# One fused model kernel: a new order at the begin, at the first head pair, at the passage to the output product, behind the last experts, in the embedding gate and ahead of the attention

## The chip, the cores and the metric

The kernel runs on one core of one Trainium2 chip, all in fp32. The metric is the device time of one execution in microseconds (us); before the change the median of three runs is 2388.33 (2387.68 to 2388.81). Lower is better.

## The reference

Two layers over x of 512 tokens by 1024. Layer 0 mixes with a gated delta rule (16 value heads of 128), layer 1 with latent attention (16 heads). Behind each mixer come 64 experts, two for each token, and a gate with an embedding p of 256:

```python
for i in range(DEPTH):
    h = rms_norm(x, norm_mix_g[i])
    if i % 2 == 0: x = x + gated_deltanet(h, ...)
    else:          x = x + mla_attention(h, cos, sin, ...)
    h = rms_norm(x, norm_ffn_g[i])
    x = x + hierarchical_moe(h, ...)      # 64 experts: 1024 -> 2*256 -> 1024, top 2 of a group
    gate = jax.nn.sigmoid(rms_norm(x, norm_ple_g[i]) @ ple_w_gate[i])
    x = x + (p[i] @ ple_w_proj[i]) * gate
return rms_norm(x, final_norm_g)
```

The attention starts with h @ w_in, of which 256 columns are a query part with an rms norm of its own, 128 a key and value part with another, and 64 a key part that is turned by the angles of the positions.

## The kernel before

Tokens lie in four tiles (T = 4) of 128 partitions; x stays in SBUF (`x_res`), its norm is turned into `hT` (features on partitions), `big` holds other rows, and the ring `g.w` has four buffers of 24 KB a partition in which all weights and most work tiles lie. A program is a list of stages. Each stage is a `Block` with one instruction list for each engine, in the order written; semaphores order the engines among themselves, and at the end of a stage all engines meet at a barrier. SyncE (`sp`) issues nearly all loads, in the order written, on one queue; ScalarE issues the experts' result rows, GpSimd the gathers.

The stages that the change touches:

- `stage_setup` (L97): SyncE loads x, six gains and the first weights (`load_first`) and waits for x and the gains. `stage_norm` (L174 is its block) makes rstd of all tiles, scales, turns and evicts them.
- `stage_delta`: eight head pairs. SyncE writes the running decays to DRAM element by element (L1760), asks for the weights of pair 1 (L1563) and then reads the decay rows of pair 0 back, broadcast over the partitions (L1755). The products of the next pair's input (L1808) fill TensorE's gaps. In the last pair the product of the first six heads with w_out stands in their place (L1840, `AHEAD`).
- `stage_out_route` (`project`, L1269): the other ten heads times w_out for each tile, four from `early_rows`, six from slots whose loads are issued in this stage (L1247), then the router.
- `stage_experts`: 16 passes of four experts. Gate and up (L369), the gather of the next pass's tokens (L353), down (L386). Expert 63 lies in `hT` and `last_down` from the beginning. SyncE loads each expert when its buffer is free. ScalarE copies the result (L466) and issues four row writes (L469).
- `stage_overflow`: blocks of experts with over 32 tokens; here none in layer 0 and one in layer 1 (L513, L521).
- `stage_ple`: gathers of the rows (L614) and their addition (L720); p turned (L654) and times w_proj (L624, 8 steps of 512 columns, copied by `take_p`, L680); x turned (L634) and times w_gate (L647, 8 steps); sigmoid (L708), product and sum (L735, L738), squares of the next norm (L684).
- `stage_norm` for layer 1, whose SyncE part loads the attention's input weights (`load_mla_in`), and `stage_mla_in` (L895, L899 products, L904 the turned key duplicated, L917 to L929 on ScalarE, L946 to L969 on DVE).

## Time and profile before

| what | us |
|---|---|
| median of 3 runs | 2388.33 |
| profiled execution | 2392.62 |
| its span | 2390.7 |

From the table of stages (us of the span, busy TensorE, DMA share, granted clock as a share of 2.4 GHz):

| stretch | what | length | PE busy | DMA share | clock |
|---|---|---|---|---|---|
| 0 to 33.2 | setup and first norm | 33.2 | 6.1 | 0.54 | 1.00 |
| 33.2 to 102.15 | gates, first pair's input | 69.0 | 59.1 | 0.67 | 0.83 |
| 102.15 to 666 | head pairs | 563.9 | 554.4 | 0.28 | 0.99 |
| 772 to 1233 | experts, layer 0 | 461.0 | 356.3 | 0.99 | 0.90 |
| 1233 to 1272 | their end | 39.0 | 16.9 | 0.76 | 0.75 |
| 1272 to 1292 | gate stage, first part | 20.0 | 19.3 | 0.62 | 0.81 |
| 1292 to 1350 | gate products | 58.0 | 57.6 | 0.00 | 1.00 |
| 1350 to 1366 | norm of layer 1 | 16.0 | 5.3 | 0.57 | 0.79 |
| 1366 to 1405 | attention's entry | 39.0 | 31.6 | 0.08 | 0.93 |
| 2270 to 2296 | overflow, layer 1 | 26.0 | 19.0 | 0.02 | 0.57 |

A timeline line has start, length, engine, source line, operation, what is written from what, the count of merged instructions, and in brackets how long the engine stood idle before and what released it. "SPq" and "ACTq" are DMA issues. A busy share is no bound by itself; what matters in a stage is which wait ends last.

### The profile page before, as it was taken

To read this page: it belongs to the slowest core of one execution; us is meant where nothing else is said; L and a number is where in the kernel's file an instruction comes from. 1 tells how busy PE (TensorE), PEld (TensorE's weight loads), DVE (VectorE), ACT (ScalarE), POOL (GpSimd) and SP (SyncE) were. 2 spreads that over 40 slices of the span, in tenths; PEclk is the share of its full clock that TensorE was granted. 3 is DMA by queue.
4 is the path that set the end of the run, shared out by engine and by line. 5 is a ranking of instruction groups with operands and counts; after the bars stand their busy time and mean duration, and the time that the engine had idled before them with its cause. 6 is when DMAs were issued, how large, how long until landed. Compare 5 with 4: busy or idle time off the path is not lost. (4 is left out here: it accounts for less than half of the span.)

```text
span 2390.7 us, 44722 instructions
## 1 busy us (share of the span) xinstructions
PE 2002.8 (84%) x17287; PEld 1345.1 (56%) x17287; DVE 781.9 (33%) x1992; ACT 494.9 (21%) x1058; POOL 91.5 (4%) x127
## 2 busy tenths in 40 slices
PE   5899999999987877777767889999978777777587
PEld 4366555666544766666653445554456666656353
DVE  1245555544412422121212335651034222222122
ACT  4332333333112000000003323330020000000022
POOL 1101111110100000000001000000000000000010
PEclk8999999999998988998888999999989999898779
DMA  3733233222144899999993211104159999999921
GB/s 92 64 76 78 51 77 68 53 60 76 27 188 158 345 421 424 424 422 424 424 389 146 54 46 27 33 22 163 53 220 420 423 423 423 424 424 422 380 73 44
DMA packets 192705, 511.63 MB, mean 214 GB/s; under 512 B 67440, under 2 KB 134896, under 8 KB 175856
## 3 DMA queue, kind: packets, MB, share of 16 engines
q1 hardware_dynamic: 165552, 485.14, 54.3%
q10 hardware_dynamic: 24768, 16.94, 2.2%
q0 software_dynamic: 2304, 8.39, 1.0%
q8 instruction: 60, 0.98, 0.2%
q14 instruction: 21, 0.17, 0.0%
HBM read 485.60 MB, written 24.81 MB: 213 GB/s over the span
## 5 line engine op out<-in xcount | busy, mean ns | idle before, releaser
L369 PE MATMUL bank<-w_ring,big 128*32 128x128 f32 x8064 | 298.0, 310 | 152.2 <-DMA w_ring<-in_moe_w_down 150.3
L369 PEld LDWEIGHTS bank<-w_ring,big 128*32 128x32 f32 x8064 | 261.1, 125 | 203.1 <-DMA w_ring<-in_moe_w_down 139.0
L1808 PE MATMUL bank<-hT,w_ring 128*128 128x512 f32 x768 | 345.6, 601 | 8.9 <-ACT big L2165 8.9
L353 PE MATMUL bank<-big 128*128 128x128 f32 x2048 | 287.5, 299 | 27.3 <-DVE dest_now L299 27.3
L353 PEld LDWEIGHTS bank<-big 128*128 128x128 f32 x2048 | 264.1, 209 | 57.0 <-issue 42.5
L1808 PEld LDWEIGHTS bank<-hT,w_ring 128*128 128x128 f32 x768 | 143.5, 192 | 170.9 <-issue 170.9
L425 DVE TENSOR_TENSOR um<-bank,half 128x128 f32<-128x128 f32 x128 | 37.3, 292 | 597.4 <-ACT sg L462 596.8
L1269 PE MATMUL bank<-w_ring,big 128*128 128x512 f32 x416 | 183.5, 602 | 6.9 <-PEq L1728 5.9
L386 PE MATMUL bank<-w_ring,hTe 128*32 128x256 f32 x2016 | 136.6, 389 | 46.3 <-DVE hTe L437 46.3
L466 ACT ACTIVATE y<-bank 128x256 f32<-128x256 f32 x128 | 49.2, 384 | 452.7 <-PE bank L386 445.2
L1269 PEld LDWEIGHTS bank<-w_ring,big 128*128 128x128 f32 x416 | 79.7, 193 | 106.4 <-issue 106.4
L462 ACT ACTIVATE sg<-bank 128x64 f32<-128x64 f32 x128 | 28.7, 224 | 451.4 <-PE bank L369 429.0
L647 PE MATMUL bank<-w_ring,hT 128*128 128x512 f32 x256 | 111.2, 592 | 0.0
L386 PEld LDWEIGHTS bank<-w_ring,hTe 128*32 128x32 f32 x2016 | 52.9, 110 | 85.9 <-DVE hTe L437 63.6
L647 PEld LDWEIGHTS bank<-w_ring,hT 128*128 128x128 f32 x256 | 48.2, 190 | 58.4 <-issue 58.4
L614 POOL DMA_INDIRECT big<-rows_out,dest x16 | 17.4, 1086 | 1595.7 <-POOLq L498 1591.5
L1976 DVE SCALAR_TENSOR_TENSOR w_ring<-bank,gdn_conv_w_now,w_ring 128x511 f32<-128x511 f32 (+2 forms) x96 | 71.0, 745 | 19.3 <-ACT w_ring L2149 17.0
L437 DVE COPY hTe<-bank 128x64 f32<-128x64 f32 x128 | 28.5, 223 | 111.6 <-PE bank L379 111.6
L379 PE MATMUL bank<-sel,h 128*128 128x64 f32 x256 | 48.5, 271 | 19.6 <-DVE h L430 19.5
L1365 DVE TENSOR_TENSOR x_res<-bank,x_res 128x512 f32<-128x512 f32 x16 | 11.1, 692 | 148.0 <-PE bank L1269 148.0
L379 PEld LDWEIGHTS bank<-sel,h 128*128 128x128 f32 x256 | 39.1, 193 | 28.3 <-DVE h L430 26.9
L1910 PEld LDWEIGHTS bank<-w_ring 128*128 128x128 f32 x384 | 47.0, 193 | 12.0 <-issue 12.0
(335 smaller groups left out, 2332.1 us busy)
## 6 DMA issues: line engine op xcount, KB each, us to landing
w_ring<-in_moe_w_gate_up SPq DMA_DIRECT2D x127, 2048.0 KB, 24.2
w_ring<-in_moe_w_down SPq DMA_DIRECT2D x127, 1024.0 KB, 24.0
rows_out<-y ACTq DMA_DIRECT2D x516, 32.0 KB, 5.5
w_ring<-in_gdn_w_in SPq DMA_DIRECT2D x16, 1024.0 KB, 6.8
w_ring<-in_gdn_w_in SPq DMA_DIRECT2D x16, 512.0 KB, 4.8
w_ring<-in_ple_w_gate SPq DMA_DIRECT2D x2, 4096.0 KB, 14.8
w_ring<-in_mla_w_out SPq DMA_DIRECT2D x12, 512.0 KB, 9.8
w_ring<-gdn_decay_rows SPq DMA_DIRECT2D x8, 512.0 KB, 9.8
```

The source lines that it names most:

```text
L353: last = pe.matmul(g.bank[k // 4][:, P * (k % 4):P * (k % 4 + 1)], dealt(g.xn[:, t, :])[:, k, :], m.sel[:, t, :], start=t == 0, stop=t == ...
L369: last = pe.matmul(g.bank[2 + j][32 * q:32 * q + 32, 0:P].rearrange("p (h c) -> p h c", h=2), m.xT[side][:, k, SLOTS * i:SLOTS * (i + 1)], ...
L379: pe.matmul(g.bank[4 + r][:, 0:2 * SLOTS], m.h2[r][:, :, :].rearrange("p h c -> p (h c)"), g.sel[:, :, :].rearrange("p i s -> p (i s)"), s ...
L386: last = pe.matmul(g.bank[6 + r][32 * q:32 * q + 32, 0:256], m.hTe[r][:, n, :], m.dn[j][:, n, 256 * q:256 * (q + 1)], start=n == 0, stop=n ...
L425: dve.tensor_tensor(m.um[j][:, :, :], g.bank[2 + j][:, 64:128].unsqueeze(1).to_broadcast([P, 2, 64]), g.half[:, :].unsqueeze(2).to_broadca ...
L462: act.activation(m.sg[j][:, :], g.bank[2 + j][:, 0:64], ACT.Silu).then_inc(S["sg"], 1)
L466: act.activation(m.y[j][:, :], g.bank[6 + j][:, 0:256], ACT.Copy).then_inc(S["y"], 1)
L647: last = pe.matmul(g.bank[n % 4][:, :], g.hT[:, k, t * P:(t + 1) * P], s.wg[:, k, 512 * h:512 * (h + 1)], start=k == 0, stop=k == KD - 1)
L1269: last = pe.matmul(g.bank[2 * t + n][:, :], oT[:, k, t * P:(t + 1) * P], w[:, 512 * n:512 * (n + 1)], start=k == done, stop=k == HEADS - 1)
L1808: last = pe.matmul(g.bank[PROJ[tile]][:, :], weights(tile)[:, k, :], g.hT[:, k, :], start=k == 0, stop=k == KD - 1)
L1910: last = pe.matmul(g.bank[5 + 2 * i][:, 64 * t:64 * (t + 1)], s.Tm[i][:, t, :], s.Wc[i][:, t, :], start=True, stop=True)
L1976: dve.scalar_tensor_tensor(out=c[:, lag:], in0=src[:, 0:SEQ - lag], scalar=cw[:, CONV - 1 - lag:CONV - lag], in1=c[:, lag:], op0=ALU.mult, ...
```

## The change

- Setup: x comes in four loads, one for each tile; the waits for x and gains move into the first norm.
- Delta: the first decay rows are read back ahead of the weights of pair 1. Behind the last pair, TensorE adds four more heads of tile 0 to banks 0 and 1, and `stage_out_route` leaves these out (`begun`).
- Experts: in the last pass the order is 60, 61, 63, 62. p and w_proj are loaded behind the down product of expert 59, the gate weights in eight loads behind the 62nd down product; their places in the ring move. The turn of p and the first two of its eight products (with their copies) move from `stage_ple` to the end of `stage_experts`. ScalarE's last pass stands outside its loop.
- Gate stage: six products of p instead of eight. In layer 0 it ends with the load of the attention's weights, and turns the new x for the next norm (`turn_next`, `take(t, 1)`), unscaled by rstd.
- Attention: `stage_norm` is gone for layer 1. `stage_mla_in` makes rstd itself. The keys get it through DRAM: 512 elements written, read back broadcast over partitions and multiplied into the table of cosines and sines. In the two inner norms it cancels but for epsilon, which is corrected.

```diff
@@ -96,18 +96,17 @@
 
 def stage_setup(nc, g, m, gd, a):
 
-    step, small, xin = g.sem("setup_step"), g.sem("small_loaded"), g.sem("x_loaded")
+    step = g.sem("setup_step")
     with nc.Block() as block:
         @block.sync
         def _(sp):
-            sp.dma_start(g.x[:, :, :], a["x"][0].rearrange("(t p) d -> p t d", p=P)).then_inc(xin, 16)
+            for t in range(T):
+                sp.dma_start(g.x[:, t, :], a["x"][0, t * P:(t + 1) * P, :]).then_inc(g.x_in[t], 16)
             for n, src in enumerate((a["norm_mix_g"], a["norm_ffn_g"], a["norm_ple_g"])):
                 for layer in range(2):
                     sp.dma_start(g.gains[:, 2 * n + layer, :],
-                                 src[layer].rearrange("(p k) -> p k", k=KD)).then_inc(small, 16)
+                                 src[layer].rearrange("(p k) -> p k", k=KD)).then_inc(g.gains_in, 16)
             load_first(sp, m, gd, a)
-            sp.wait_ge(small, 96)
-            sp.wait_ge(xin, 16)
...
+                    act.wait_ge(g.x_in[t], 16)
                     square_sums(act, g, t, g.big, sq)
...
@@ -310,6 +314,11 @@
     y_out = [g.sem(f"{tag}_y_out{i}") for i in range(2)]
     gcol = g.gains[:, 2 + layer, :]
     PASSES = EXPERTS // NBUF
+    s = ple_memory(g)
+
+    def place(it, i):
+
+        return (0, 1, 3, 2)[i] if is_int(it, PASSES - 1) else i
...
             load_turn(PASSES - 1, NBUF - 1)
+            sp.wait_ge(S["dn"], EXPERTS - NBUF)
+            load_ple_proj(sp, a, s, layer, m.ple_in[layer])
             sp.wait_ge(S["dn"], EXPERTS - NBUF + 1)
             sp.wait_ge(S["finished"], FINISHED[4])
             with sp.If(overflow_blocks(sp, m) > 0):
                 load_overflow(sp, m, a, layer, 0)
             sp.wait_ge(S["dn"], EXPERTS - NBUF + 2)
-            load_ple_proj(sp, a, ple_memory(g), layer, m.ple_in[layer])
-            sp.wait_ge(S["dn"], EXPERTS - 1)
-            ple_load(sp, a, g, layer, ple_w)
+            load_ple_gate(sp, a, s, layer, ple_w)
...
+                e = place(it, i)
+                return NBUF if e == NBUF - 1 and is_int(it, PASSES - 1) else e
...
             turn(PASSES - 1, 1)
+            turn_p(pe, g, m, s, layer, pp)
+            for n in range(2):
+                p_product(pe, g, s, pp, n)
...
             scalar_turn(act, 0)
-            with act.Fori(1, PASSES) as it:
+            with act.Fori(1, PASSES - 1) as it:
                 scalar_turn(act, it)
+            scalar_turn(act, PASSES - 1)
+            for k in range(2):
+                act.wait_ge(pp["p_turned"], k + 1)
+                act.activation(s.pT[:, k, :], g.bank[k][:, :], ACT.Copy).then_inc(pp["pT"], 1)
+            for n in range(2):
+                take_p(act, g, s, pp, n)
...
-    take = workspace(g, 1, 1)
-    s.p, s.pT, s.wp = take(T, PLE), take(2, SEQ), take(2, D)
-    s.proj = workspace(g, 0, 1)(T, D)
-    s.wg = workspace(g, 2, 2)(KD, D)
+    kept, proj = workspace(g, 3, 1), workspace(g, 2, 1)
+    s.wg = [g.w[:, 1, D * k:D * (k + 1)] for k in range(6)] + [kept(D) for _ in range(2)]
+    s.p, s.pT, s.wp = kept(T, PLE), kept(2, SEQ), kept(2, D)
+    s.proj = proj(T, D)
...
+def load_ple_gate(sp, a, s, layer, signal):
+    w = a["ple_w_gate"][layer].rearrange("(p k) n -> p k n", k=KD)
+    for k in range(KD):
+        sp.dma_start(s.wg[k], w[:, k, :]).then_inc(signal, 16)
+
+
+P_BANKS = (2, 3, 0, 1, 2, 3, 0, 1)
+GATE_AFTER = (7, 8, 5, 6)
+
+
+def turn_p(pe, g, m, s, layer, S):
+    pe.wait_ge(m.ple_in[layer], 32)
+    for k in range(2):
+        for t in range(T):
+            last = pe.transpose(g.bank[k][:, t * P:(t + 1) * P], s.p[:, t, k * P:(k + 1) * P], g.ident[:, :])
+        last.then_inc(S["p_turned"], 1)
+    pe.wait_ge(S["pT"], 2)
+
+
+def p_product(pe, g, s, S, n):
+    t, h = n // 2, n % 2
+    if n >= 4:
+        pe.wait_ge(S["p_taken"], n - 3)
+    for k in range(2):
+        last = pe.matmul(g.bank[P_BANKS[n]][:, :], s.pT[:, k, t * P:(t + 1) * P], s.wp[:, k, 512 * h:512 * (h + 1)],
+                         start=k == 0, stop=k == 1)
+    last.then_inc(S["p_product"], 1)
+
+
+def take_p(act, g, s, S, n):
+    t, h = n // 2, n % 2
+    act.wait_ge(S["p_product"], n + 1)
+    act.activation(s.proj[:, t, 512 * h:512 * (h + 1)], g.bank[P_BANKS[n]][:, :], ACT.Copy).then_inc(S["p_taken"], 1)
...
+            if load_next:
+                load_next(sp)
...
-                    pe.wait_ge(taken, n + 5)
+                    pe.wait_ge(pp["p_taken"], GATE_AFTER[n])
...
+            def turn_next(t):
+                pe.wait_ge(add, 2 * t + 2)
+                pe.wait_ge(ev, 2 * t + 6)
+                for h in range(2):
+                    for k in range(KD // 2):
+                        last = pe.transpose(g.bank[turn_bank[t] + h][:, k * P:(k + 1) * P],
+                                            by_place(g.x[:, t, :])[:, KD // 2 * h + k, :], g.ident[:, :])
+                    last.then_inc(tp, 1)
+
+            for n in range(2, 6):
+                p_product(pe, g, s, pp, n)
             turn(0)
...
             project(5)
+            if layer == 0:
+                turn_next(0)
             project(6)
+            if layer == 0:
+                turn_next(1)
             project(7)
+            if layer == 0:
+                turn_next(2)
+                turn_next(3)
 
...
+            take_p(act, g, s, pp, 2)
+            take_p(act, g, s, pp, 3)
             square(0, (added, 2), squares)
-            take_p(4)
+            take_p(act, g, s, pp, 4)
+            take_p(act, g, s, pp, 5)
             square(1, (added, 4), squares)
-            take_p(5)
-            take_p(6)
+            take_p(act, g, s, pp, 6)
+            take_p(act, g, s, pp, 7)
             square(2, (added, 6), squares)
-            take_p(7)
             square(3, (added, 8), squares)
...
+            gated(4)
+            gated(5)
+            if layer == 0:
+                take(0, 1)
+            gated(6)
+            if layer == 0:
+                take(1, 1)
+            gated(7)
+            if layer == 0:
+                take(2, 1)
+                take(3, 1)
...
+            sp.wait_ge(xs, 2)
+            sp.dma_start(rows_d.rearrange("a b p -> p (a b)"), g.rstd[:, :], allow_slow_non_contiguous=True).then_inc(xs_out, 16)
             for i in range(2):
                 load_head(sp, s, a, 0, i)
+            sp.wait_ge(xs_out, 16)
+            sp.dma_start(s.rows_r, rows_d.rearrange("a b p -> a (b p)").partition_broadcast(P)).then_inc(xs_in, 16)
...
-            pe.wait_ge(kd, 1)
+            pe.wait_ge(kd, 2)
...
+            act.activation(g.lnss[:, :], g.ss[:, :], ACT.Ln, scale=1.0 / D, bias=g.eps[:, 0:1]).then_inc(xs, 1)
+            act.wait_ge(xs, 1)
+            act.activation(g.rstd[:, :], g.lnss[:, :], ACT.Exp, scale=-0.5).then_inc(xs, 1)
...
+            dve.tensor_scalar(s.e2, g.ss[:, :], EPS / D, EPS * EPS, ALU.mult, ALU.add).then_inc(bias, 1)
             dve.wait_ge(tab, 1)
+            dve.wait_ge(xs_in, 16)
+            dve.tensor_tensor(s.cs_k.rearrange("p (a b) -> p a b", a=2), s.rows_r, s.cs.rearrange("p (a b) -> p a b", a=2), ALU.mult).then_inc(kd, 1)
             dve.wait_ge(mm, 1)
-            dve.tensor_tensor(s.n, g.bank[4][:, :], s.cs, ALU.mult).then_inc(kd, 1)
+            dve.wait_ge(kd, 1)
+            dve.tensor_tensor(s.n, g.bank[4][:, :], s.cs_k, ALU.mult).then_inc(kd, 1)
+            dve.wait_ge(sq, 2 * T)
+            dve.wait_ge(bias, 1)
+            for v, n in ((s.sq, QL), (s.skv, KVL)):
+                dve.scalar_tensor_tensor(out=v, in0=v, scalar=1.0 / n, in1=s.e2, op0=ALU.mult, op1=ALU.add).then_inc(bias, 1)
...
+                    if t == 0 and k < begun:
+                        continue
...
+            sp.wait_ge(S["decay_out"], 16)
+            decay_rows(0)
             load_next(1, 0)
             load_next(1, 1)
-            sp.wait_ge(S["decay_out"], 16)
-            decay_rows(0)
...
+            pe.wait_ge(early_in, 16)
+            pe.wait_ge(S["ahead_added"], 2 * T)
+            for k in range(EARLY):
+                for n in range(2):
+                    pe.matmul(g.bank[n][:, :], oT.rearrange("p h t i -> p h (t i)")[:, AHEAD + k, 0:P],
+                              early_rows(g, 1)[:, k, 512 * n:512 * (n + 1)], start=k == 0, stop=False)
...
-                    w_in = g.sem("mla_w_in")
-                    stage_norm(nc, g, "mla_norm", 1, lambda sp: load_mla_in(sp, ml, a, w_in))
-                    stage_mla_in(nc, g, ml, a, w_in)
+                    stage_mla_in(nc, g, ml, a, mla_w_in)
```

## Rows read from the trace of the kernel before

**Rows 1.** The page, its head.
```profile
span 2390.7 us, 44722 instructions
```

**Rows 2.** Timeline of the gate stage in layer 0, from 1274 to 1314.
```profile
1274.66 13.07 PE L624 MATMUL bank<-w_ring 128*128 128x512 f32 x24 [0.69 <-ACT w_ring L688]
...
1279.49 2.65 DVE L720 SCALAR_TENSOR_TENSOR x_res<-big,expert_w,x_res 128x1024 f32<-128x1024 f32 x2 [0.81 <-DMA big<-rows_out,dest]
...
1287.57 1.04 PE L634 MATMUL bank<-ident,x_res 128*128 128x128 f32 x8
...
1291.89 7.03 PE L647 MATMUL bank<-w_ring,hT 128*128 128x512 f32 x16
...
1299.64 13.90 PE L647 MATMUL bank<-w_ring,hT 128*128 128x512 f32 x32
```

**Rows 3.** Timeline of the setup: first and last DMA issues, ScalarE's start.
```profile
0.80 0.45 SPq L103 DMA_DIRECT2D x_res<-in_x  x1
...
9.28 5.19 SPq L1563 DMA_DIRECT2D w_ring<-in_gdn_w_in  x4
...
15.55 1.28 ACT L154 ACT_TABLE_LOAD   x1 [15.55 <-PEq L47]
```

**Rows 4.** Timeline around the stall ahead of the first head pair.
```profile
86.00 0.39 SPq L1755 DMA_DIRECT2D w_ring<-gdn_decay_rows  x1
...
97.10 1.29 DVE L2112 TENSOR_TENSOR w_ring<-w_ring,gdn_tab_now 128x512 f32<-128x512 f32 x2 [17.33 <-issue]
...
102.15 8.79 PE L1808 MATMUL bank<-hT,w_ring 128*128 128x512 f32 x16 [8.87 <-ACT big L2165]
```

**Rows 5.** DMA issues of 58 to 90 (count, KB each, us to landing).
```profile
gdn_decay_rows<-big SPq DMA_DIRECT2D x1, 32.0 KB, 27.0
```

**Rows 6.** The page's DMA issues, same columns, the whole span.
```profile
w_ring<-gdn_decay_rows SPq DMA_DIRECT2D x8, 512.0 KB, 9.8
```

**Rows 7.** Timeline of the passage from the delta stage to the output product.
```profile
670.33 1.28 DVE L2122 TENSOR_TENSOR big<-w_ring,big 128x512 f32<-128x512 f32 x2
...
671.95 28.22 PE L1269 MATMUL bank<-w_ring,big 128*128 128x512 f32 x61 [5.95 <-PEq L1728]
```

**Rows 8.** DMA issues at 671.9 (first slot) and at 673.7 (fifth slot).
```profile
w_ring<-in_gdn_w_out SPq DMA_DIRECT2D x1, 512.0 KB, 3.3
...
w_ring<-in_gdn_w_out SPq DMA_DIRECT2D x1, 512.0 KB, 8.3
```

**Rows 9.** Timeline of the end of the experts in layer 0.
```profile
1241.45 3.64 PE L369 MATMUL bank<-w_ring,big 128*32 128x128 f32 x64 [2.83 <-DMA w_ring<-in_moe_w_down]
...
1249.14 3.53 PE L369 MATMUL bank<-w_ring,big 128*32 128x128 f32 x64 [1.16 <-DMA w_ring<-in_moe_w_down]
...
1255.38 1.93 PE L369 MATMUL bank<-hT,big 128*32 128x128 f32 x64
...
1256.27 2.89 ACTq L469 DMA_DIRECT2D rows_out<-y  x4
...
1272.04 1.94 PE L654 MATMUL bank<-ident,w_ring 128*128 128x128 f32 x8 [9.89 <-PEq L498]
```

**Rows 10.** Timeline in layer 1, the first instruction of the overflow stage.
```profile
2270.37 0.29 DVE L295 TENSOR_TENSOR big<-iota_s,dest_over 128x128 f32<-128x128 f32 x1 [14.09 <-PEq L317]
```

**Rows 11.** Timeline from the last gate product of layer 0 to the attention's entry.
```profile
1349.67 0.69 ACT L708 ACTIVATE big<-bank,rstd 128x512 f32<-128x512 f32 x1 [5.14 <-PE bank L647]
...
1351.84 1.06 ACT L684 ACTIVATE big<-x_res 128x1024 f32<-128x1024 f32 x1 [1.48 <-DVE x_res L738]
...
1366.21 7.13 PE L895 MATMUL bank<-hT,w_ring 128*128 128x512 f32 x16 [2.56 <-DMA w_ring<-in_rope_cols]
...
1393.82 1.02 PE L904 MATMUL bank<-w_ring 128*128 128x512 f32 x2
```

**Rows 12.** Stretches: busy by engine, granted clock, DMA share, GB/s.
```profile
668.00:670.00 2.00, 0.00 (x0) 0.00 (x0) 0.99 (x2) 1.49 (x3) 0.00 (x0) 0.69 0.00 0
...
36.00:46.00 10.00, 10.00 (x49) 10.00 (x48) 0.00 (x0) 0.00 (x0) 1.63 (x7) 0.50 0.01 2
```

112 lines of the change are left out of this document (48 added, 64 removed).

## The prediction

> **What bounds the kernel now.** I read the span first [rows 1]; the profiled execution took 2392.6 us around it, 4.3 us above the median of the runs shown, 2388.3. The sum is made against the profiled execution and its difference is then taken off the median. No single engine bounds the whole. The table of stages in the profile section shows DMA full in the middle of both expert stages and TensorE full in the head loops and in the embedding gate. So I went on with the timeline at each place the diff touches, and looked for what releases TensorE there. One unit helps: the trace has two records for each fp32 matmul in the code, and 16 more records of the gate product take 13.90 - 7.03 = 6.87 us [rows 2], 0.43 us a record at full clock, so 6.9 us for eight matmuls of 512 columns, the length of one gate step.
>
> **Begin.** Before, SyncE issues x, the gains and the first weights until 9.28 + 5.19 = 14.47, and ScalarE starts at 15.55, at the barrier [rows 3]. The issuing holds the barrier, not x: the waits that the change drops cost nothing. It adds three DMA issues of up to 0.45 us [rows 3], 1.35 in all; but four issues that end the list take 1.3 us each, which looks like a queue that pushes back, and this may absorb them. Bounds: 0 and 1.35 lost; I take 0.5 lost. The gain and x waits behind the norm come long after the landings.
>
> **First pair.** TensorE idles 8.87 us before 102.15, waiting for the gate's silu, which stands on ScalarE behind the decay exponentials; these need the decay rows, and DVE starts on them at 97.10 [rows 4]. The rows are issued at 86.00, because the write of 8192 single elements lands 27.0 us after its issue [rows 5], and they come 11.1 us later, behind two weight loads of 512 KB. The change puts these two loads behind the rows. Over the eight pairs the median landing is 9.8 [rows 6], so 1.3 us come for certain; if the element write no longer shares the engines with the loads it may end earlier. Ends: 0 (the two loads, now issued at 86.4, arrive too late for the next product) and 8.9 (the whole stall). I take 2.
>
> **Passage to the output.** TensorE stops at 666.0 and starts again at 671.95 [rows 7]. Now it does four heads of tile 0 there, 4 x 2 matmuls, 16 records, 6.9 us: until 672.9. DVE's last gating ends at 671.61 [rows 7], so the barrier moves 1.3 us back, to about 673.2. Then comes what the removed work had covered: the first w_out slot is issued only behind the barrier and lands 3.3 us later, the fifth 8.3 us after an issue that comes 1.8 us into the stage [rows 8], the sixth about 1.3 later. TensorE waits until 676.5 for slot 0 and ends tile 0 at about 684.6 + 1.7 + 1 = 687.4. Before, tile 0 was 40 records, 17.2 us, plus a clock at half speed: 61 records took 28.2 us [rows 7] where 26.2 were due, 1.9 lost; so it ended at 690.9. Gain 3.5, or 1.6 if the half clock is paid once more in the idle 3.6 us. I take 2.5; ends -1.3 (only the barrier's shift counts) and +4. Were the slots there, it would be 6.9 + 1.9 - 1.3.
>
> **End of the experts.** DMA brings the weights: expert 61 starts at 1241.45, expert 62 at 1249.14, and 63, long since loaded, runs last from 1255.38 [rows 9]. With 63 ahead of 62, TensorE goes on at 1249.14 - 1.16 = 1247.98 with 63 while 62 lands. Before, 62 and 63 end 13.0 us behind 1249.14 (the idle time of 9.89 before 1272.04 begins at 1262.15). After, the same two end 13.0 behind 1247.98, less 1.6 where the first of them runs at full clock (3.53 against 1.93 us): about 1259. But TensorE now has more to do before the barrier: eight transposes (half of 1.94 at full clock), two copies, then two products, 8 records, 3.4 us at full and 6.9 at half clock, and these start only when ScalarE has issued the last rows (before, one such group of issues took 2.89 us beside the gate load [rows 9]). That is 1259 + 4.4 (copy of y, issues, two copies) + 6.9 + 0.7 = 1271, and a barrier of about 1 behind it (an estimate). So the barrier gives back what the order gained: TensorE enters the gate stage at about 1272.4, not 1272.04 [rows 9]. I take 0.4 lost in layer 0, ends 3 gained and 3 lost. In layer 1 the barrier at 2270.37 [rows 10] waits for rows behind 3 + 1.5 + 4 MB of loads, whose order changes and whose sum doesn't: 1.2 gained, ends 0 and 3.
>
> **Embedding gate.** Before, 19.85 us pass from 1272.04 to the first gate product at 1291.89 [rows 2, 9]: transposes, two copies, 24 records in 13.07 us (half clock at first), turn 1.04, 8 records. After, the stage starts with 16 records, 6.9 to 8.6 us. Next is late: the second row set is added at 1279.49 + 1.3 = 8.7 us after the start (the gather, unchanged). Then turn 1.0, 8 records 3.4, and the copy of product 6, which stands on ScalarE behind the second square: 13.5 us. Gain 6.3 in each layer, 12.6; ends 3 (gathers later) and 9 each. From there TensorE runs the eight gate steps back to back in both kernels.
>
> **Norm removed in layer 1's attention.** Before, the last gate product ends at 1349.6, x is complete at 1351.84, and the first product of the attention starts at 1366.21, the last 2.56 us on the weights' landing [rows 11]: 16.6 us. After, two turns of 1.04 us [rows 2] lie ahead of the last product, and behind it DVE must add (2.2), take tile 2 (1.4) and tile 3 (1.4), then the barrier of 1: 2.1 + 6.0 = 8.1. The weights are issued some 50 us earlier, by SyncE's last work of the gate stage, and are covered by the gate steps. I take off 1 for a clock that may have fallen in the last gap of 2.7 us: in the passage it fell between the stop at 666.0 and 670, 0.69 as the mean of 668 to 670 [rows 12]. Gain 7.6, ends 5 and 9. New in the attention's entry: Ln, Exp, a row written as 512 single elements, eight head loads, a broadcast back, one multiply. TensorE asks for the result behind 40 matmuls, 1393.82 - 1366.21 = 27.6 us after the start [rows 11]. Priced by its elements the write is 27.0 / 16 = 1.7 us, and even with 3 for the exponentials (two table loads of 1.28 [rows 3] and what they load for), 5 for eight issues of head weights and 11.1 for the broadcast it is there after 21. Two small DVE steps in the inner norms lie beside ScalarE's table load. Cost 0.
>
> The Trainium skill, "DMA: Bandwidth & Descriptors", section "Rules for kernel authors", speaks against the new write: a non-contiguous last dimension becomes one descriptor per element, and should be rearranged. The trace agrees for the write of 8192 elements, 27.0 us [rows 5]; the sum above already charges for elements, and the cover of 27.6 us pays it.
>
> **Sum.** -0.5 + 2 + 2.5 - 0.4 + 1.2 + 12.6 + 7.6 = 25.0 us. The profiled execution would be 2367.6, the median 2388.3 - 25.0 = 2363.3.
>
> **Rivals.**
> *Late row.* The small write costs latency and not elements, and takes the 27.0 us of the large one; with 3 before and 11.1 behind it the scaled angles come at 41, TensorE waits 14 us at its duplicate product. Against it: the number of elements is a sixteenth. Gain 11, 2377.
> *The barrier eats the overlap.* In both layers the two products run at half clock behind ScalarE's issues and the gate load holds back the last rows, 3 us late each; gathers are no earlier. Gain 25 - 2.6 - 4.2 = 18, 2370. For it: TensorE idles before them, and the clock was at half there. Against it: the layer 1 barrier is set by DMA.
> *More than counted.* The element write ends 4 us sooner, the clock holds in the passage and at the attention's entry (+1 and +1), and the gate load, issued a whole expert earlier, frees the last rows' landing by 2 to 3 us in each layer. Gain 34 to 36, 2353.
> *Slower.* The clock. In 36 to 46 TensorE was busy without a pause and was granted half [rows 12], so being busy does not bring full speed in itself. The attention's first 40 matmuls took 27.6 us at full clock, behind a burst of 32 transposes that the change removes; at half speed throughout they take 27.6 more, and the kernel is 2.6 us slower, 2391. It decides from 25 us lost on. Against it: in the passage the 512-column products started at half too and lost only 1.9 us.
>
> **How the numbers follow.** The forecast, gain 20 to 30: 0.58. More than counted: 0.14. The barrier: 0.13. Late row: 0.09. Slower, through the clock or several such losses: 0.04. 0.02 remain for no change. The likeliest is the forecast: 2363.3, its own range 2358 to 2369. For 8 in 10 the range goes from the middle of the larger gain, 2353, to 2374, halfway to the late row. A change of 0.2% (4.8 us) is about what a measurement of this kernel tells from none. Only the last two cases fall short of it: faster 0.94, within 0.02, slower 0.04.
>
> **What would show it.** First pair: the stall before the second group of products at about 6 us or less, and the decay rows landing 10 us or less behind their issue. Passage: eight matmuls in the old gap, and a new wait for w_out slots of some 3.6 us. Gate stage: first gate product 13 to 14 us behind its first matmul. Attention: no norm stage, first product about 8 us behind the last gate product, DVE not waiting for the broadcast when the products end. Begin: ScalarE's first table load between 15.5 and 17. I am wrong if the duplicate product waits for the scaled angles, if the barrier behind the experts stands later than before by over 3 us, or if TensorE's clock stays at half behind the entry.

## The result, and the profile after

The changed kernel's four executions have a median of 2355.93 us (2348.48 to 2357.95), the kernel before 2388.01 in four too. The medians differ by 32.1 us; the ratio of the times is 0.986, 95% interval 0.984 to 0.988, which is a gain of 33.7 us (1.4%). Timed again later, the changed kernel had the ratio 0.986 once more. 2363.3 was forecast, with 2353 to 2374 as the range; the time lies in the range, and 2.1 us below the narrower one of the forecast, 2358 to 2369. So the direction was right and the sum, 25.0 us, about a quarter too small.

The two profiled executions lie further apart than the medians: 2392.62 before [rows 1] and 2348.48 after, 44.1 us. But the changed kernel's executions spread over 10 us, and the profiled one is its shortest. What follows therefore rests on the profiles of twelve runs, one each, compared by stretches of the same work.

The page of the changed kernel (TensorE is busy for 1992.9 us of a span that is 44.2 us shorter):

```profile
span 2346.5 us, 44648 instructions
PE 1992.9 (85%) x17287; PEld 1333.5 (57%) x17287; DVE 783.3 (33%) x1998; ACT 485.8 (21%) x1040; POOL 93.1 (4%) x127
```

The first pair, from the timeline of TensorE and of SyncE's queue (start and length in us, engine, line, operation, tiles, count, idle time before it and what ended that), and the transfers of the decay tile:

```profile
32.87 10.42 PE L1681 MATMUL bank<-big,hT 128*128 128x32 f32 x64 [1.65 <-PEq L173]
94.22 6.23 PE L1885 MATMUL bank<-hT,w_ring 128*128 128x512 f32 x10 [4.60 <-ACT big L2248]
...
55.36 0.42 SPq L1837 DMA_DIRECT2D gdn_decay_rows<-big  x1
79.70 0.39 SPq L1832 DMA_DIRECT2D w_ring<-gdn_decay_rows  x1
...
DMA to landing us min/median/max: 9.0/9.6/24.3
```

The stall that stood at 8.87 us [rows 4] is 4.60, and the write that took 27.0 [rows 5] lands in 24.3.

The passage to the output, TensorE, SyncE's queue and DVE's first sum:

```profile
656.27 1.98 PE L2027 MATMUL bank<-w_ring,ones 128*128 128x512 f32 x4 [0.46 <-ACT w_ring L2310]
658.09 7.03 PE L2046 MATMUL bank<-w_ring,big 128*128 128x512 f32 x16
668.69 30.81 PE L1346 MATMUL bank<-w_ring,big 128*128 128x512 f32 x64 [3.56 <-DMA w_ring<-in_gdn_w_out]
...
665.38 2.78 SPq L1322 DMA_DIRECT2D w_ring<-in_gdn_w_out  x6
...
681.51 0.69 DVE L1442 TENSOR_TENSOR x_res<-bank,x_res 128x512 f32<-128x512 f32 x1 [17.64 <-PE bank L1346]
```

The eight matmuls stand in the old gap of 5.95 us [rows 7], and in its place is the wait for the first slot, 3.56 us (3.6 was forecast). Behind it 64 records take 30.81 us where 27.5 are due at full clock: 3.3 us are lost at the half level of 1.2 GHz, against 1.9 before.

The end of layer 0's experts, the gate stage and the attention's entry: TensorE, and ScalarE's issue of the last rows and its last copy of an early product:

```profile
1247.90 1.07 PE L396 MATMUL bank<-w_ring,hTe 128*32 128x256 f32 x16 [0.32 <-DVE hTe L450]
1249.45 1.86 ACTq L482 DMA_DIRECT2D rows_out<-y  x4
...
1252.50 3.70 PE L628 MATMUL bank<-w_ring 128*128 128x512 f32 x8 [2.51 <-ACT w_ring L493]
1256.24 0.60 ACT L636 ACTIVATE w_ring<-bank 128x512 f32<-128x512 f32 x1 [1.12 <-PE bank L628]
...
1258.89 8.64 PE L628 MATMUL bank<-w_ring 128*128 128x512 f32 x16 [2.69 <-PEq L517]
1267.74 1.16 PE L676 MATMUL bank<-ident,x_res 128*128 128x128 f32 x8 [0.20 <-DVE x_res L764]
...
1273.21 3.24 PE L689 MATMUL bank<-w_ring,hT 128*128 128x512 f32 x7 [0.88 <-ACT w_ring L636]
...
1332.64 1.04 PE L698 MATMUL bank<-ident,x_res 128*128 128x128 f32 x8
1335.03 1.16 PE L698 MATMUL bank<-ident,x_res 128*128 128x128 f32 x8 [1.35 <-DVE x_res L783]
1338.42 9.84 PE L959 MATMUL bank<-hT,w_ring 128*128 128x512 f32 x16 [2.22 <-PEq L47]
...
1368.73 1.02 PE L968 MATMUL bank<-w_ring 128*128 128x512 f32 x2
```

TensorE enters the gate stage at 1258.89, where it was 1272.04 [rows 9]; the first gate product comes 14.3 us later (19.85 before, [rows 2, 9]). The barrier in front of the stage now waits for ScalarE's copy of the second early product: it ends at 1256.84, the last rows have landed at 1254.8, and the stage opens at 1258.89. That order holds in both layers of all six profiles that leave this end as the change has it: the rows have landed 1.1 to 3.5 us ahead of the last copy. The attention's first 16 records follow the last transposes after a barrier, at half clock for a while (9.84 us where [rows 11] has 7.13). Layer 1, TensorE:

```profile
2224.22 1.66 PE L396 MATMUL bank<-w_ring,hTe 128*32 128x256 f32 x16 [0.32 <-DVE hTe L450]
2235.73 11.63 PE L532 MATMUL bank<-big 128*128 128x32 f32 x64 [2.77 <-DVE dest_over L303]
2258.53 8.88 PE L628 MATMUL bank<-w_ring 128*128 128x512 f32 x16 [4.04 <-PEq L517]
2272.12 3.24 PE L689 MATMUL bank<-w_ring,hT 128*128 128x512 f32 x7 [0.38 <-ACT w_ring L636]
```

The overflow stage starts 35.6 us earlier than before [rows 10], against the 18.7 that the terms up to there sum to; part of it is spread between executions, as the next paragraphs show.

**The stretches in ten more profiles.** Each is between two TensorE starts of the same work unless named otherwise, in us; "duplicate product" is the one that duplicates the turned key in the attention's entry. "Without" are the profiles that lack the edit in question, "with" those that have it and leave the stretch as the change does.

| stretch | without | with: mean (range, profiles) | gain | forecast |
|---|---|---|---|---|
| start to decay write issued | 59.0, 54.8 | 57.0 (54.8 to 59.5, 10) | none to be told | -0.5 |
| decay write issued to second products | 43.1, 44.1, 42.4 | 39.0 (37.8 to 40.6, 9) | 4.2 | 2 |
| product with ones to first sum of x (DVE) | 26.3, 27.5, 26.0 | 24.0 (22.5 to 25.2, 8) | 2.6 | 2.5 |
| layer 0: expert 60's down to gate stage | 34.5, 31.0 | 32.0 (31.1 to 33.2, 6) | 0.7, not told from none | -0.4 |
| gate stage to first gate product, both layers | 19.9, 19.7, 20.0, 19.5 | 13.8 (13.2 to 14.5, 16) | 6.0 each | 6.3 each |
| first gate product to duplicate product | 101.9, 102.0, 101.9 | 95.2 (94.5 to 95.6, 8) | 6.7 | 7.6 |
| layer 1: expert 60's down to overflow's first product | 35.8 | 31.7 (28.3 to 34.8, 6) | 4.1 | 1.2 |

The 31.0 of layer 0 is b_split's, the kernel before with its gate load cut in eight (below). From expert 60's down to the last down it runs the same code as the kernel before and takes 20.3 us where that took 23.5, so one pair of profiles says nothing of this stretch. For layer 1 only the kernel before is put down, as the cut load changes the stretch there.

The gains sum to 30 us, of the 32 to 34 of the whole. The 44.1 between the two profiles is 12 us more than the medians' difference, which is spread between executions. A piece of it is seen: the gates' 64 products of 32 columns took 13.27 us before, at a granted clock of 0.53, and 10.42 after (L1681 in the fence of the first pair), at 0.68, with nothing of the change in them.

### The profile page after: what moved, and what is told of

Its sections match the earlier page's. It is cut to its first block and busy times, and to the rows that moved or that the text cites. A ratio compares the mean times of both kernels' runs of the same rounds, so it can differ in the third digit from the quotient of the medians.

```text
span 2346.5 us, 44648 instructions
## 1 busy us (share of the span) xinstructions
PE 1992.9 (85%) x17287; PEld 1333.5 (57%) x17287; DVE 783.3 (33%) x1998; ACT 485.8 (21%) x1040; POOL 93.1 (4%) x127
## 5 line engine op out<-in xcount | busy, mean ns | idle before, releaser
L363 PEld LDWEIGHTS bank<-big 128*128 128x128 f32 x2048 | 262.2, 208 | 52.2 <-issue 37.8
L1346 PE MATMUL bank<-w_ring,big 128*128 128x512 f32 x400 | 176.2, 601 | 4.5 <-DMA w_ring<-in_gdn_w_out 3.6
L1442 DVE TENSOR_TENSOR x_res<-bank,x_res 128x512 f32<-128x512 f32 x16 | 11.1, 692 | 143.8 <-PE bank L1346 143.8
L389 PEld LDWEIGHTS bank<-sel,h 128*128 128x128 f32 x256 | 39.3, 194 | 24.3 <-DVE h L443 22.9
```

The costliest lines, as they stand in the source:

```text
L363: last = pe.matmul(g.bank[k // 4][:, P * (k % 4):P * (k % 4 + 1)], dealt(g.xn[:, t, :])[:, k, :], m.sel[:, t, :], start=t == 0, stop=t == ...
L389: pe.matmul(g.bank[4 + r][:, 0:2 * SLOTS], m.h2[r][:, :, :].rearrange("p h c -> p (h c)"), g.sel[:, :, :].rearrange("p i s -> p (i s)"), s ...
L1346: last = pe.matmul(g.bank[2 * t + n][:, :], oT[:, k, t * P:(t + 1) * P], w[:, 512 * n:512 * (n + 1)], start=k == done, stop=k == HEADS - 1)
```

## The experiments

All start from the changed kernel unless said otherwise, and each was timed beside the kernel before.

**again: the changed kernel itself.**

> The changed kernel itself, unaltered, to see which of the milestones of its first profile stand again. Its profiled execution took 2348.5 us and was the shortest of the four, where the others took 2354 to 2358. Theory A (the gain of 44 us that the two profiles show is the change's): the milestones stand within 0.5 us each, and the ratio is 0.982 or less. Theory B (some 10 us of the 44 are the clock's, which was granted differently in stretches where both kernels issue the same instructions): the waits and the idle times repeat within 0.3 us, but the 64 products of 32 columns in the gates (10.42 us in the first profile, 13.27 in the kernel before) and the 64 of the overflow block (11.63 against 13.87) come out anywhere between those two figures, and the ratio stands at 0.985 to 0.987. I take B.

Measured: ratio 0.986 (0.984 to 0.988), times from 2348.4 to 2360.2. The waits repeat: 3.52 us for the slot, 2.22 at the attention's entry, 2.69 at the gate stage. The gates' products take 10.53 us here, but 11.46 to 13.02 in the next profiles, whose edits lie behind them: theory B. From here on stretches are compared: the ratios' intervals are 0.3% to 0.4% wide, which is more than most single parts are worth.

**u_pair: the first pair's order undone.**

```diff
-            sp.wait_ge(S["decay_out"], 16)
-            decay_rows(0)
             load_next(1, 0)
             load_next(1, 1)
+            sp.wait_ge(S["decay_out"], 16)
+            decay_rows(0)
```

> The changed kernel with the first two weight loads of the second pair put back between the write of the decay rows and the wait for it. Counted in the prediction: this edit brings 2 us (1.3 of a faster landing of the row read, 0.7 of a faster write). The traces of before and after: the write lands in 24.3 instead of 27.0 us, the read in 9.4 instead of 11.1, 4.3 to 4.4 us together. If the trace is right, the write lands again in 26.5 to 27.5 us and the read in 10.5 to 11.5, TensorE's stall before the transposes of v goes from 4.6 back to about 8.9, and everything behind is 4.3 us later. If the gain came from something else (the clock ahead of the stall, the new load order at the beginning), the write stays at 24 to 25 us and the stall below 7.

```profile
L1837 SPq DMA_DIRECT2D gdn_decay_rows<-big x1: 413/413/413, 57.7 to 57.7; - x1
...
DMA to landing us min/median/max: 9.3/9.8/26.8
...
100.13 4.43 PE L1885 MATMUL bank<-hT,w_ring 128*128 128x512 f32 x5 [8.18 <-ACT big L2248]
```

(The decay tile's transfers and TensorE's timeline of this run.) The write takes 26.8 us again, the stall is 8.18, and from the write's issue to the products pass 42.4 us against 39.0. Ratio 0.987. The edit is worth 3.4 to 4.2 us. With the order of the change the write landed in 23.1 to 26.0 us (nine profiles, mean 24.5), without it in 27.0, 28.1 and 26.8; the read in 9.4 against 10.8 as the means. In u_pair the two weight loads are the only edit, so it is their transfers beside the write that make it longer.

**u_begun: the early heads put back into the output stage.**

```diff
-            pe.wait_ge(early_in, 16)
-            pe.wait_ge(S["ahead_added"], 2 * T)
-            for k in range(EARLY):
-                ...
...
-                    stage_out_route(nc, g, m, a, 0, "gdn_out", a["gdn_w_out"][0], 1, early_in, AHEAD, AHEAD + EARLY,
+                    stage_out_route(nc, g, m, a, 0, "gdn_out", a["gdn_w_out"][0], 1, early_in, AHEAD, 0,
```

> The changed kernel with the four heads of tile 0 taken out of the end of the head pairs and put back into the output stage. The prediction counted 2.5 us for the early heads, with the half clock paid once more in the worst case for 1.6; the traces show 1.07. Trace theory: the idle time of 3.56 us before the first slot's product goes, the output stage starts with four heads whose weights are there, the barrier is 1.2 us earlier, the first 40 products of the stage take 1.9 us more than at full clock instead of the 3.3 that the 64 products lose now, and x_res's first sum comes 1.0 to 1.3 us later than with the early heads. Rival, the count of the prediction: 2.5 us later. Rival, the early heads are worth nothing and the 1.07 came from the clock: no difference within 0.4 us.

```profile
659.89 1.98 PE L2027 MATMUL bank<-w_ring,ones 128*128 128x512 f32 x4 [0.46 <-ACT w_ring L2304]
667.82 32.66 PE L1346 MATMUL bank<-w_ring,big 128*128 128x512 f32 x72 [5.94 <-PEq L1805]
```

(TensorE's timeline.) The old gap is back, 5.94 us; 72 records take 32.66 where 31.0 are due, so 1.7 us are lost at half clock. The 3.3 of the first profile with the early heads is no measure of them: in the eight with this passage the first 64 records lose 0.5 to 3.3 us, mean 2.1, and 1.7, 2.0 and 3.2 in the three without. The first sum comes 26.0 us behind the product with ones; with the early heads it is 24.0 as the mean of eight. The first two profiles alone had said 1.07; the prediction's 2.5 is the better figure. Ratio 0.986.

**u_norm: layer 1's norm stage, attention entry and memory as before.**

> The changed kernel with layer 1's norm stage, the attention entry and its memory as before (no transposes of x in the gate stage, the scale applied to x ahead of the transposes, the input weights loaded in the norm stage). The prediction counted 7.6 us for this part, the traces show 9.1 from the last gate product to the first attention product, less 2.7 for the first products at half clock: 6.4. Trace theory: last gate product to first attention product 16 to 17 us again, the first 16 attention products 7.1 us and not 9.8, the duplicate product about 6.4 us later against the last gate product. Rival: the half clock of the attention entry hangs on something else than the missing burst of transposes, and is there with the norm stage too; then this part is worth 9.1. Rival: the broadcast row delays the products or the heads behind them; then it is worth less than 6.

```profile
1344.89 5.54 PE L218 MATMUL bank<-ident,big 128*128 128x128 f32 x32 [8.71 <-DVE big L202]
1352.65 7.13 PE L935 MATMUL bank<-hT,w_ring 128*128 128x512 f32 x16 [2.22 <-DMA w_ring<-in_rope_cols]
...
1380.26 1.02 PE L944 MATMUL bank<-w_ring 128*128 128x512 f32 x2
```

(TensorE's timeline.) With the burst of 32 transposes in front, the entry's first records take 7.13 us; without it 8.80 to 9.89 in eight profiles (9.84 in the first), behind the same idle time of 2.22 us. From the first gate product to the duplicate product it is 101.9 us against 95.2: the part is worth 6.7, near the trace theory's 6.4. Ratio 0.988.

**u_order: the old order of the last four experts.**

```diff
-        return (0, 1, 3, 2)[i] if is_int(it, PASSES - 1) else i
+        return i
```

> The changed kernel with the last four experts in their old order (62 ahead of 63); the early issue of p and the gate weights, the two early p products and all else stay. Measured from the start of expert 60's down products: the kernel before needs 34.5 us to the first TensorE work of layer 0's gate stage, and 35.8 to the overflow block's first product in layer 1; five traces with the new order give 31.1 to 33.2 (mean 32.1) and 28.3 to 34.8 (mean 31.4). Prediction's count: the order itself brings 1.2 (TensorE doesn't wait for expert 62's weights) plus 1.6 of full clock, so it would be 34 to 35 in layer 0 and 33 to 34 in layer 1. Rival, the order brings little and the gain at the experts' end comes from the gate weights being issued an expert earlier, so that the last rows land sooner: within 0.7 us of the means 32.1 and 31.4. With the old order TensorE should show an idle time of 2 us or more on the weights ahead of expert 62 again.

```profile
1233.86 1.07 PE L396 MATMUL bank<-w_ring,hTe 128*32 128x256 f32 x16 [0.32 <-DVE hTe L450]
1237.42 3.61 PE L379 MATMUL bank<-w_ring,big 128*32 128x128 f32 x64 [2.48 <-DMA w_ring<-in_moe_w_down]
...
1248.01 1.07 PE L396 MATMUL bank<-last_down,hTe 128*32 128x256 f32 x16 [0.32 <-DVE hTe L450]
...
1258.89 3.67 PE L628 MATMUL bank<-w_ring 128*128 128x512 f32 x8 [2.70 <-PEq L517]
```

The wait of 2.48 us for expert 62's weights is back. But the stretches read 31.3 us in layer 0 (34 to 35 was the count's figure, 32.1 the rival's) and 34.1 in layer 1 (33 to 34 against 31.4): nearer to the rival in one, to the count in the other. From expert 60's down to the last down, six stretches with the old order in three kernels take 20.3 to 23.5 us, mean 21.6, and eighteen with the new one 16.5 to 22.8, mean 19.4. That is 2 us for the order (1.3 in layer 0 alone), within a spread of 6 us, much of which is the clock: the stretch of 16.5 us was granted 0.91, one of 22.1 with the same code 0.69. Ratio 0.986. The sign is likely, the size is not settled.

**u_prod: p's transposes, copies and first two products back in the gate stage.**

> The changed kernel with the transposes of p, their two copies and the first two p products moved back into the gate stage; order and loads of the experts' end stay. Prediction's count of these parts: in front of the barrier they cost what the order gains there (0.4 us net loss) and in the gate stage they bring 6.3. Traces: gate stage start to first gate product 19.85 and 19.73 us before, 13.95 as the mean of ten stretches with the change; experts' end 2.4 us shorter in layer 0 and not longer. Trace theory: the barrier behind the experts is set by the landing of the last rows, about 4 us behind ScalarE's last issue, and the early products, which end 5.0 us behind it in layer 0, cost about 1 us of it; so without them the barrier opens 0.5 to 1.5 us earlier and the gate stage takes 18.5 to 20 us: the kernel loses 4 to 5 us a layer. Rival (the prediction's): the barrier opens 5 to 6 us earlier, and the kernel loses about 0 to 1.5 a layer.

```profile
1241.37 1.07 PE L396 MATMUL bank<-w_ring,hTe 128*32 128x256 f32 x16 [0.32 <-DVE hTe L447]
1251.24 1.94 PE L610 MATMUL bank<-ident,w_ring 128*128 128x128 f32 x8 [8.80 <-PEq L509]
1253.87 13.38 PE L620 MATMUL bank<-w_ring 128*128 128x512 f32 x24 [0.69 <-ACT w_ring L728]
```

The barrier opens 9.9 us behind the last down products, where it is 12.0 with the early products (mean of six): they cost 2.1 us there, half a us more than I had allowed, not the 5 to 6 of the rival. Without them the rows' landing sets the barrier, 2.3 us before it opens. The gate stage takes 20.2 and 19.1 us to its first product. From the last down to the first gate product it is 30.0 against 25.9 us in layer 0 and 54.2 against 50.5 in layer 1: the early work is worth 4.2 and 3.8. Ratio 0.990 (0.989 to 0.992), against 0.986: the only single part that the whole time shows.

**u_gateload: the gate weights issued late.**

```diff
-            sp.wait_ge(S["dn"], EXPERTS - NBUF + 2)
+            sp.wait_ge(S["dn"], EXPERTS - 1)
             load_ple_gate(sp, a, s, layer, ple_w)
```

> The changed kernel with the gate weights issued behind the third of the last four experts, as before, and not behind the second. Theory (rows land behind the gate load): in layer 1, ScalarE's last issue of rows to the opening of the barrier was 9.7 us before and 6.7 in the two first traces of the change, where ScalarE's own copies end only 1.2 us ahead of it; with the late load the last 4 MB are in flight when the last rows are issued, so the opening comes 8 to 10 us behind the issue in layer 1 and 9 in layer 0 (now 7.6): 1.5 to 3 us lost in each layer, and the first gate product not later than that. Rival: rows and weights take different queues and the rows' landing does not care; then no difference over 0.5 us. Second rival: the gate weights come late for the first gate product, over 3 us lost.

From 2215 to 2238 us, SyncE's queue (packets, MB, share of 16 engines) and the landing of the experts' rows:

```profile
q1 hardware_dynamic: 2339, 8.86, 94.8%
...
DMA to landing us min/median/max: 4.6/5.5/8.4
```

In layer 1 the opening comes 6.7 us behind the last issue, as in the changed kernel, and the overflow block's first product 11.6 us behind the last down products, 12.2 being the mean of the changed kernels. Layer 0: 10.8. Ratio 0.986. My theory fell: the early issue brings nothing to the time. The opening by itself would not have told, as the early copies set it here too; the rows' landing does, 8.4 us at most in layer 1 against 8.3 and 9.2 in two profiles of the changed kernel. In layer 0 the last rows do land later (5.1 us at most, 3.9 in the changed kernel's first profile), but still ahead of the copies. Yet the kernel before needs 15.0 us in layer 1. What else had changed was the load's form: one of 4096 KB before, eight of 512 KB now. Two kernels test that.

**b_split: the kernel before, its gate load issued as eight, and nothing else.**

```diff
-    sp.dma_start(ple_memory(g).wg, a["ple_w_gate"][layer].rearrange("(p k) n -> p k n", k=KD)).then_inc(wsem, 16)
+    w = a["ple_w_gate"][layer].rearrange("(p k) n -> p k n", k=KD)
+    for k in range(KD):
+        sp.dma_start(ple_memory(g).wg[:, k, :], w[:, k, :]).then_inc(wsem, 16)
...
-            pe.wait_ge(wsem, 16)
+            pe.wait_ge(wsem, 16 * KD)
```

> The kernel before, with its 4096 KB load of the gate weights issued as eight loads of 512 KB at the same place, and nothing else. The run with the late gate load refuted the theory that the early issue lets the last rows land sooner: with eight loads issued at the old place the rows of layer 1's last experts landed in 5.5 us (8.4 at most), as with the early issue (5.4, 8.3), where the kernel before has 8.2 (13.2 at most) beside its one load. New theory: what held the rows back is the one large load (7.1 KB a packet against 3.9), so with eight loads the last down products to the overflow block's first product in layer 1 take 11.5 to 12.5 us and not 15.0, the rows' largest landing is under 9, and the kernel gains 1 to 5 us. Rival: the new order of the experts or the other buffers do it, then the rows still take 13 us at most and the 15.0 stay. The rest of this profile is a second look at the kernel before: gate stage start to first gate product 19.8 in both layers, first gate product to duplicate product 101.9, ones product to first sum 26.2, decay write to the resumed products 43.

First the kernel before, from 2251 to 2271 us (queue: packets, MB, share of 16 engines; the rows' landing; TensorE behind the barrier), then the same of b_split, from 2244 to 2266:

```profile
q1 hardware_dynamic: 822, 5.82, 70.1%
...
DMA to landing us min/median/max: 6.4/8.2/13.2
...
2271.32 13.87 PE L513 MATMUL bank<-big 128*128 128x32 f32 x64 [13.06 <-DVE dest_over L299]
```

```profile
q1 hardware_dynamic: 2140, 6.51, 74.6%
...
DMA to landing us min/median/max: 4.7/4.9/5.3
...
2261.93 2.34 PE L513 MATMUL bank<-big 128*128 128x32 f32 x10 [9.37 <-DVE dest_over L299]
```

The rows land in 5.3 us at most and not 13.2, those issued last, for which the barrier waits, in 5.0 and not 8.6, and TensorE waits 9.37 us and not 13.06. Last down to the overflow's first product: 10.4 against 15.0. Of these 4.6 us some 0.9 are the clock's, as the last down products took 1.07 us here and 1.93 in the kernel before. In layer 0 it is 10.6 against 11.0: there too the rows beside the load land sooner (5.3 us at most against 11.2), but the last of them took only 5.8 before and take 5.3 now. So the gain is layer 1's. Ratio 0.9987 (0.9977 to 0.9996), some 3 us for an edit of a few lines.

**late_two: late, and as two loads of 3 MB and 1 MB.**

> The changed kernel with the gate weights issued late, as in the run before, and as two loads (six rows of weights to one buffer, 3 MB, and two rows, 1 MB) in place of eight. By the theory that the size of a load's pieces holds the rows back: the rows of layer 1's last experts land in 8 us as the median and 11 to 13 at most, and the last down products to the overflow block's first product take 14 to 15 us where eight late loads had 11.6; 2 to 3 us are lost in layer 1 and up to 3 in layer 0. By the rival (something else in the change lets the rows land sooner): 5.5 us, 8.4 at most, and 11.6 stay.

From 2215 to 2240 us, the same three views as for b_split:

```profile
q1 hardware_dynamic: 1281, 8.67, 82.9%
...
DMA to landing us min/median/max: 5.2/6.9/10.7
...
2240.21 13.87 PE L532 MATMUL bank<-big 128*128 128x32 f32 x64 [7.70 <-DVE dest_over L303]
```

The rows take up to 10.7 us where eight late loads had 8.4 (those issued last 10.7 and 4.9), and the overflow's first product comes 16.7 us behind the last down products, not 11.6: 5.1 us lost, more than expected. In layer 0 the barrier opens 11.7 us behind the last down and not 10.8, which the last down at half clock (1.93 us and not 1.07) makes up. Ratio 0.987. Both kernels, with one profile each, say the same: a packet of SyncE's queue holds 7.1 KB as the mean beside the one large load (5.82 MB in 822), 3.0 KB beside the eight of b_split, 3.8 beside the eight late ones, 6.8 beside the two, and where the packets are large the rows on ScalarE's queue land late. The cut also spreads the issue (the eight take SyncE 3.9 us in b_split, the two 0.8, the one 0.3), and no run holds the packets' size apart from that. The Trainium skill, "DMA: Bandwidth & Descriptors", section "Queues, rings and completion order", has the rule: an engine goes round robin between the queues that it has work for and drains a whole packet of one before it takes the next. The trace agrees with it as far as it goes: up to 13.2 us beside packets of 7.1 KB, 5.3 beside 3.0 KB.

**v_all: three additions to the changed kernel.**

```diff
+            sp.dma_start(early_rows(g, 1, 6)[:, EARLY:, :], ...heads 10 and 11 of w_out...).then_inc(more_in, 16)
...
-            square(1, (added, 4), squares)
             take_p(act, g, s, pp, 6)
+            square(1, (added, 4), squares)
...
-            add_rows(1)
+            add_rows(1, (0,))
             take(0)
+            add_rows(1, (1,))
...
                 turn_next(2)
...
+                mla_product(pe, g, ml, 0, range(0, KD // 2))
                 turn_next(3)
+                mla_product(pe, g, ml, 0, range(KD // 2, KD))
```

> The changed kernel with three additions. (1) Six instead of four heads of the output weights are loaded ahead in the gated stage, so that behind the barrier TensorE has heads 10 and 11 of tile 0 to do (8 records, 3.4 us) while the first slot lands; four slots remain. (2) In the gate stage ScalarE copies p product 6 ahead of the second square and VectorE takes tile 0 ahead of the last row of tile 1. (3) Layer 1's first attention products of tile 0 are done in the gate stage, half of them ahead of the last transposes and half behind. If idle time is what lowers the clock: (1) the idle 3.5 us and the slow products behind it go, ones product to first sum from 24.4 (mean of four) to 19 to 21; (2) 0.4 to 0.9 us in each layer, gate stage start to first gate product about 13.3; (3) 1.35 us idle time before the last transposes and 1.3 of the 2.2 at the entry go, and the entry's first products keep full clock: first gate product to duplicate product from 95.2 (mean of four) to 90 to 91.5. About 10 us in all, ratio 0.982. Rival: the clock falls at the barrier's idle time however short (0.9 us), then (1) is worth 2.5 and (3) 2.5, ratio 0.984. Rival for (3): the row of the scale, issued behind the barrier, is late for the duplicate product, which has 5 us less cover: up to 2 us of it come back as a wait.

```profile
657.96 7.03 PE L2058 MATMUL bank<-w_ring,big 128*128 128x512 f32 x16
665.29 7.11 PE L1356 MATMUL bank<-w_ring,big 128*128 128x512 f32 x16 [0.30 <-PEq L1815]
672.61 17.86 PE L1356 MATMUL bank<-w_ring,big 128*128 128x512 f32 x41 [0.21 <-DMA w_ring<-in_gdn_w_out]
...
1331.53 1.04 PE L698 MATMUL bank<-ident,x_res 128*128 128x128 f32 x8
1332.41 2.75 PE L931 MATMUL bank<-w_ring,hT 128*128 128x384 f32 x8
1336.17 7.11 PE L971 MATMUL bank<-hT,w_ring 128*128 128x512 f32 x16 [1.01 <-PEq L47]
```

(TensorE's timeline.) Passage: 19.4 us against 24.0; the wait for the slot is 0.21, and the clock granted from 665.3 to 690 is 1.00. Gate stage to first product 13.6 and 13.0 against 13.8: next to nothing, as TensorE waits 2.03 us for the gathered rows in layer 0, and waits 1.6 to 2.2 without the edit wherever it reaches that point at full clock. First gate product to duplicate product 89.9 against 95.2, and the scaled angles are still in time. Median 2348.47, ratio 0.983 (0.981 to 0.985), 39 us under the kernel before and the lowest of all; 7 to 8 us under the changed kernel by the ratios, whose intervals touch, and 10 to 11 by the stretches of this one profile.

## Why the prediction was right in its sign and too small in its sum

- **Begin.** 0.5 was charged, inside what can't be told: ScalarE's first table load starts at 15.45 against 15.55 [rows 3] in the first pair, and at 14.9 to 16.4 in the ten profiles with the edit (mean 15.7), where b_split has 14.91. In the first pair the last four issues took 4.92 us and not 5.19, so the queue's pushing back may have absorbed a part, as suspected; it isn't shown.
- **First pair, mis-sized.** 2 taken, 4.2 measured, inside 0 to 8.9. I trusted the row read's gain (1.3; it came, 1.4) and gave the element write 0.7; it got 2.8 us shorter as the mean, as the loads no longer run beside it.
- **Passage.** 2.5 forecast, 2.6 measured; the wait of 3.56 us is the one predicted. Of the sum's two cases, 3.5 without and 1.6 with the half clock paid once more, neither is clean: it is paid (0.5 to 3.3 us, mean 2.1), about as without the early heads.
- **End of the experts, layer 0: right path, two terms too large.** "The barrier gives back what the order gained" is what happens: the early products' copies set the barrier. But the charge was 12.0 us from the end of the last down to the last copy, and 7.7 to 9.6 are measured: eight records take 3.70 us in twelve stretches of eighteen and 5.1 to 5.5 in six, where 6.9 was allowed. As the rows take most of that time to land anyway, the early work costs 2.1 us (u_prod). The order, put at 2.8, gives 1.3 here. The two errors go against each other, and the net, forecast at -0.4, can't be told from none (0.7, with 34.5 and 31.0 us for the same work without the change). That the net comes near is in part luck.
- **End of the experts, layer 1, mis-sized for a wrong reason.** "3 + 1.5 + 4 MB of loads, whose order changes and whose sum doesn't" looked at bytes. What holds the last rows back is the form of the load beside them: eight loads for one took 4.6 us off (b_split, 0.9 of it the clock's), of which the early products take back 1.7 (12.2 against u_prod's 10.5). 4.1 gained, 1.2 forecast; 2.8 of the 4.1 lie behind the last down, the rest in front of it, where the spread is larger than that. The rival "more than counted" had named the right place, and the wrong cause: the earlier issue (u_gateload: nothing).
- **Embedding gate.** 6.3 a layer forecast, 6.0 measured. In layer 0 it comes by the steps told: the turn waits for the second row set and starts 8.8 to 9.3 us behind the stage's start (8.7 forecast), whether the first 16 records take 7.1 us or 8.6. In layer 1, behind an idle time of 4.0 us, they take 8.6 to 10.2 in all nine profiles.
- **Norm removed.** 7.6 forecast, 6.7 measured: 1 us was taken off for the clock, and it took 1.7 to 2.8 in eight profiles (9.84 us in the first against 7.13 in [rows 11]). The scaled row is there 19.0 us after the stage's start (21 forecast; the duplicate product comes at 30.3), but with other terms: the write of 512 elements landed in 11.5 us, seven times the 1.7 that the count of elements gave, the broadcast in 4.4 and not 11.1, and the 5 us for the issues of head weights pass while the write lands. The errors nearly cancel, which is luck.
- **The rivals.** Late row: no, though the small write does cost more latency than its elements. The barrier eats the overlap: no, 2.1 of 6. Slower by the clock: it fell in the passage and at the entry, where it was looked for, and cost up to 3 us a place.

## What to carry over

Work moved ahead of a barrier is free as far as the barrier waits for something else, here the landing of the last rows: price it against that landing, not against the idle engine, and ask what sets the barrier afterwards: the early work saved 6 us a layer, ended behind the rows and so cost 1.7 to 2.1. A load's form counts beside small transfers that something waits for: eight loads of 512 KB let the rows of another queue through, one of 4 MB held them up. And fill the idle time behind a barrier with work whose data are there: in the one profile that tries it, it paid twice, once for the gap and once for the clock behind it (v_all, 4.6 us in the passage for a gap of 3.5). Where parts are worth less than an execution's spread, compare stretches over several profiles and take more than one of the kernel before.

## What was not expected of the hardware

- The clock granted in a stretch differs between executions of the same instructions: the gates' 64 products took 10.4 to 13.3 us in twelve profiles, and the last four experts of layer 1, from expert 60's down to the last down, 16.5 to 22.1 with the same code. One pair of profiles can be 12 us off the medians.
- An idle time does not decide by its length alone. Behind 0.30 and 1.01 us the next 16 records took 7.11 us. Behind 2.22 us at the attention's entry they took 8.80 to 9.89 in all eight profiles without the norm stage, but 7.13 in u_norm, where a burst of 32 transposes (5.54 us) comes just ahead of the 2.22. Behind the same 2.7 us of the gate stage's barrier in layer 0 they took 8.64 us in one profile and 7.1 in eight. What decides there stays open.
- 512 single elements took 10.4 to 12.0 us to land in nine profiles, 8192 took 23.1 to 28.1 in twelve (27.0 in [rows 5]): sixteen times the elements for little over twice the time.
